# Contracting the last low-part product of two attentions over 64 rows instead of 128

## The chip, the cores and the metric

The kernel runs on one NeuronCore of one Trainium2 chip, as one launch. The metric is device microseconds of that core from launch to end. Three runs of the kernel before gave 2573.17, 2574.00 and 2574.69 us, median 2574.0 us.

## The reference, cut to what matters

The program computes two transformer blocks one after the other on 1024 tokens of width 1024, all in float32. Two attentions lie in them, and the change touches the logits of both and nothing else.

```
# first block: 8 query heads share 2 key heads of width 64
logits = einsum('bqgnd,bqkgd->bqgnk', q, k) * 64 ** -0.5     # then bias, top-k mask, softmax, @ v
# second block (MLA): 4 heads, each a 128-wide part and a shared 64-wide rotary part
s = einsum('bqhd,bkhd->bhqk', q_nope, k_nope) + einsum('bqhr,bkr->bhqk', q_rope, k_rope)
p = softmax(where(mask, s * 192 ** -0.5, neg)); o = p @ v
```

Everything else (the input projections, an HGRN branch, a convolution, the MLP, the second block's projections, pooling branch and layer norm) stands as it was.

## The kernel before, in words

Each engine has its own hand-written instruction stream, and semaphores tie them together. Nothing is reordered by a planner: what stands in a stream is issued in that order.

A float32 matmul on TensorE is done here as a sum of products of split operands. An operand is rounded to a "hi" part (type float32r, one pass through the array) and the remainder is kept as "lo". The large projections (line 708) are hi·hi + hi·lo + lo·hi, each 128 rows by 512 columns.

For a head width of 64 the two parts of the query are stacked into one 128-row operand: rows 0 to 63 are q_hi and rows 64 to 127 are q_lo. That is `qS` in the first attention and the third slot of `q2S` in the second (`qr2` in the code). The key side is stacked too.

- First attention, `logits1` (lines 885 to 897): `kD` holds k_hi twice, in rows 0 to 63 and again in rows 64 to 127, so that one matmul gives q_hi·k_hi + q_lo·k_hi (line 894). `kL` holds k_lo twice and a second matmul adds q_hi·k_lo + q_lo·k_lo (line 896). A query block b of 128 tokens looks at 128·(b+1) keys, in chunks of up to 512 columns, so blocks 0 to 3 have one chunk and blocks 4 to 7 have two; the hi matmuls of all chunks come first and then the lo matmuls. There are 8 blocks of 8 heads, 64 calls. Around them stand, for each head, the transposes of the softmax result (lines 905 and 912, 128 by 128 each) and the product with the values (line 927, 64 columns). Logits are issued three heads ahead in blocks 0 to 3, and one head ahead after that.
- Second attention, `logits2` (lines 1038 to 1049): for each head and each half of 512 keys there are five matmuls in a row, three for the 128-wide part (lines 1044 to 1046), one with `kr_hi` (line 1047) and one with `kr_lo` (line 1048). There are 8 blocks of 4 heads with two halves each, so line 1048 runs 64 times. After them come the transposes of the previous head (line 854) and its product with the values (line 866).

Each matmul of the trace is preceded by a weight load of its stationary operand (the PEld rows).

Before the first attention SyncE loads its operands in this order: `qS` of block 0, `kD` twice, `kL` twice, `toep` (the position bias, which GpSimd waits for at line 660), `qS` of block 1. The semaphore `k_in` counts 16 for each of the four key loads and TensorE waits for 64 (line 938).

Elsewhere in the program two groups of matmuls contract over fewer than 128 rows: the index scores (line 772, 64 rows, in turn from partitions 0 to 63 and 64 to 127) and the bias table (line 781, 32 rows). Both have plain float32 operands, for which each matmul shows in the trace as two passes.

Of the kernel before, what the change touches and what calls it, by code (L numbers as in the profile page):

```python
# [13 lines left out]
F32 = mybir.dt.float32  # L14
# [194 lines left out]
def build(nc, t):  # L209

    with ExitStack() as ctx:  # L211
# [3 lines left out]
        def sem(name):  # L215
            return ctx.enter_context(nc.semaphore(name))

        def at(name, kb, shape, dt=F32):
            return nc.alloc_sbuf_tensor_at(name, shape, dt, offset=BASE + int(kb * 1024))
# [44 lines left out]
        kL = at("kL", 112, [P, 2, S], F32R)  # L264
# [40 lines left out]
        kr_lo = at("kr_lo", 195.5, [P, S], F32R)  # L305
# [27 lines left out]
        k_lo_d = nc.dram_tensor("k_lo_d", (64, 2, S), F32, kind="Internal").ap()  # L333
# [44 lines left out]
        k_in = sem("k_in")  # L378
# [78 lines left out]
        def C(name, rows=P):  # L457
            a, w = CST[name]
            return cst[0:rows, a:a + w]
# [12 lines left out]
        def mpair(key):  # L472
            return pair[2 + MISC[key][0]]

        def s_out(i):
            if i >= N_ATT // 2:
                return pair[2 + i % 2]
            return pair[2 + (i % 4) // 2][:, (i % 2) * HALF:(i % 2 + 1) * HALF]
# [22 lines left out]
        def wait_done(eng, key):  # L501

            s, _, f = MISC[key]
            eng.wait_ge(free[s], f + 1)

        def wait_room(pe, key):
            s, _, f = MISC[key]
            if f > 0:
                pe.wait_ge(free[s], f)

        def R(key):
            return ready[MISC[key][0]]
# [21 lines left out]
        def _(sp):  # L534
# [36 lines left out]
            sp.dma_start(kD[0:64, :, :].bitcast(F32), k_hi_d).then_inc(k_in, 16)  # L571
            sp.dma_start(kD[64:128, :, :].bitcast(F32), k_hi_d).then_inc(k_in, 16)
            sp.dma_start(kL[0:64, :, :].bitcast(F32), k_lo_d).then_inc(k_in, 16)
            sp.dma_start(kL[64:128, :, :].bitcast(F32), k_lo_d).then_inc(k_in, 16)
            sp.wait_ge(skew_out, 16)
            sp.dma_start(toep[:, :, :], bass.AP(skew, 127, [[383, P], [P * 384, HEADS], [1, 256]])) \
              .then_inc(toep_in, 16)
# [40 lines left out]
            for half in range(2):  # L618
                cols = slice(half * HALF, (half + 1) * HALF)
# [76 lines left out]
        def _(pe):  # L696
# [67 lines left out]
            for b in range(2, NB):  # L764
                for h in range(IDX_HEADS):
# [4 lines left out]
                    for c0 in range(0, P * (b + 1), HALF):  # L770
                        c1 = min(c0 + HALF, P * (b + 1))
                        mm = nc.tensor.matmul(mpair(key)[:, c0:c1],
                                              att[lo_p:lo_p + 64, 1 + h // 2, b * P:(b + 1) * P],
                                              ks[:, c0:c1], start=True, stop=True)
                    mm.then_inc(R(key), 1)
            for n in range(3, N_QK):
# [5 lines left out]
                             start=True, stop=True).then_inc(R("bias"), 1)  # L782
# [9 lines left out]
            for key in GATE_PHASE:  # L792
                h = key[1] if len(key) > 1 else None
# [8 lines left out]
                elif key[0] == "lv":  # L802
# [8 lines left out]
                    for c in range(NB):  # L811
                        cc = slice(c * P, (c + 1) * P)
                        mm = nc.tensor.matmul(mpair(key)[:, cc], ks[:, cc], qs[:, cc], start=True, stop=True)  # L813
# [4 lines left out]
                elif key[0] == "dS":  # L818
# [3 lines left out]
                    for c in range(NB - 1):  # L822
                        mm = nc.tensor.matmul(mpair(key)[:, c * P:(c + 1) * P], hkT[:, c, :], hiT[:, c, :],
                                              start=True, stop=True)
                    mm.then_inc(R(key), 1)
                elif key[0] == "o":
# [5 lines left out]
                    for c in range(NB):  # L832
                        out = mpair(key)[:, c * P:(c + 1) * P]
                        mm = nc.tensor.matmul(out, hiT[:, c, :], hattn[:, c, :], start=True, stop=(c == 0))
                        if c:
                            mm = nc.tensor.matmul(out, hS[:, c, :], hqG[:, c * P:(c + 1) * P],
                                                  start=False, stop=True)
# [47 lines left out]
            def logits1(i):  # L885
                b, h = i // HEADS, i % HEADS
                n, out, q = P * (b + 1), s_out(i), qS[:, b % 2, h, :]
                if h == 0:
                    pe.wait_ge(q_block[b % 2], 32 * (b // 2 + 1))
                if i >= 4:  # L890
                    pe.wait_ge(l1_ok, i - 3 if i < N_ATT // 2 else i - 1)
                chunks = [slice(c0, min(c0 + HALF, n)) for c0 in range(0, n, HALF)]
                for c in chunks:
                    nc.tensor.matmul(out[:, c], q, kD[:, h // 4, c], start=True, stop=False)
                for c in chunks:
                    mm = nc.tensor.matmul(out[:, c], q, kL[:, h // 4, c], start=False, stop=True)  # L896
                mm.then_inc(s_ps, 1)

            def turn1(i):
# [35 lines left out]
                                             C("ident"))  # L935
                mm.then_inc(yT_ps, 1)

            pe.wait_ge(k_in, 64)
            pe.wait_ge(unit_out[0], (N_IN + 1) // 2)
            pe.wait_ge(unit_out[1], N_IN // 2)  # L940
            wait_done(pe, ("o", HG_HEADS - 1))
# [2 lines left out]
            for i in range(N_ATT + 1):  # L944
                while i < N_ATT and issued <= ahead(i):
                    logits1(issued)
                    issued += 1
                if i < N_ATT:
                    turn1(i)
                if i >= 1:  # L950
                    values1(i - 1)
                if i % HEADS == 2 and i > HEADS:
                    turn_out1(i // HEADS - 1)
# [19 lines left out]
            for g in range(N_GROUP):  # L973
                n0 = FIRST["mlp"] + 16 * g
                if g == 0:
# [3 lines left out]
                    for half in range(2):  # L979
                        cols = slice(half * HALF, (half + 1) * HALF)  # L980
                        mm = nc.tensor.matmul(mpair("ss1")[:, cols], C("mean1024"), mt[1][:, cols],
                                              start=True, stop=True)
# [11 lines left out]
            for g in range(4):  # L994
# [3 lines left out]
                for half in range(2):  # L998
                    cols = slice(half * HALF, (half + 1) * HALF)
                    mm = nc.tensor.matmul(mpair(key)[:, cols], poolw[:, g, :], u2[:, g, cols],  # L1000
                                          start=True, stop=True)
# [36 lines left out]
            def logits2(b, h, out):  # L1038
                if h == 0:
                    pe.wait_ge(q2_in[b % 2], 32 * (b // 2 + 1))  # L1040
                qh2, ql2, qr2 = (q2S[:, b % 2, k, h, :] for k in range(3))
                for half in range(2):
                    cols = slice(half * HALF, (half + 1) * HALF)
                    nc.tensor.matmul(out[:, cols], qh2, k2[:, 0, h, cols], start=True, stop=False)
                    nc.tensor.matmul(out[:, cols], qh2, k2[:, 1, h, cols], start=False, stop=False)
                    nc.tensor.matmul(out[:, cols], ql2, k2[:, 0, h, cols], start=False, stop=False)
                    nc.tensor.matmul(out[:, cols], qr2, kr_hi[:, cols], start=False, stop=False)
                    mm = nc.tensor.matmul(out[:, cols], qr2, kr_lo[:, cols], start=False, stop=True)
                return mm

            pe.wait_ge(r_hi, 3)
# [1 line left out]
            for h in range(2, 4):  # L1053
                wait_done(pe, ("v2T", h))
            attention(1, MLA_HEADS, P, at2, logits2, lambda kb, h: V2[:, kb, h * P:(h + 1) * P],
                      0, 0)

# [1200 lines left out]
```

## Time and profile before

| | us |
|---|---|
| median of 3 runs | 2574.0 |
| the profiled execution | 2574.69 |
| its span, first to last instruction | 2572.9 |
| TensorE busy / weight loads busy | 2445.7 / 2022.7 |
| VectorE / ScalarE / GpSimd busy | 1281.0 / 558.5 / 803.9 |
| mean granted TensorE clock | 0.979 of full |

The first attention's TensorE work lies from about 877 to 1026 us of the span, the second's from 2281 to 2446 us. A matmul's row has its start and a modelled duration; neighbouring matmuls overlap in that model (a 512-column float32r matmul is shown as 0.39 us while the next one starts 0.23 us later), so the distance between starts says what one costs in a stream. The rows of weight loads (PEld) show when the array accepted a new stationary operand.

### The profile page before, as it was taken

The page shows a single profiled execution, that of the slowest core. Times are in us where ns is not written, and L with a number is a line of the kernel's source. Part 1 is how long each engine was busy: PE and PEld are TensorE (multiplying, and loading weights), DVE is VectorE, ACT ScalarE, POOL GpSimd, SP SyncE. Part 2 cuts the span into 40 slices and gives each one's busy share as a digit, 9 for nine tenths or more (in the row PEclk, how much of TensorE's full clock was granted, in tenths as well). Part 3 has the DMA queues.
Part 4 walks back from the last instruction along what each step waited for, and adds up shares of the span by engine and source line. Part 5 has one row for each costly group of instructions (what it writes and reads, how often), then busy time and mean ns, then how long its engine had stood idle before and what let it go on. Part 6 is the DMA issues. An engine that isn't in the chain of part 4 may idle for free. (4 is left out here: it accounts for less than half of the span.)

```text
span 2572.9 us, 30451 instructions
## 1 busy us (share of the span) xinstructions
PE 2445.7 (95%) x11722; PEld 2022.7 (79%) x11722; DVE 1281.0 (50%) x1639; ACT 558.5 (22%) x686; POOL 803.9 (31%) x741
## 2 busy tenths in 40 slices
PE   6999999989999899999999999999999999789996
PEld 4688878877888789787888888888888877579974
DVE  3699999975546245446541231321335200534378
ACT  3310241022222255211100000000000102334423
POOL 1123323322222364334333333333333331300154
PEclk9999999989999899999999999999999999999998
DMA  3022224642222421443111111111112110221122
GB/s 140 25 90 98 98 79 134 242 142 83 90 107 74 131 66 42 147 139 115 49 49 49 48 44 47 49 49 49 49 49 61 65 49 21 104 76 50 46 69 95
DMA packets 80036, 206.65 MB, mean 80 GB/s; under 512 B 7040, under 2 KB 30600, under 8 KB 79048
## 3 DMA queue, kind: packets, MB, share of 16 engines
q1 hardware_dynamic: 59552, 129.85, 16.0%
q10 hardware_dynamic: 20392, 75.52, 8.4%
q8 instruction: 64, 1.05, 0.2%
q14 instruction: 28, 0.23, 0.0%
HBM read 156.31 MB, written 50.34 MB: 80 GB/s over the span
## 5 line engine op out<-in xcount | busy, mean ns | idle before, releaser
L708 PE MATMUL pair<-actA,w_hi 128*128 128x512 f32 x3040 | 941.5, 391 | 0.0
L708 PEld LDWEIGHTS pair<-actA,w_hi 128*128 128x128 f32 x3040 | 568.8, 188 | 121.1 <-issue 4.8
L708 PE MATMUL pair<-actA,w_lo 128*128 128x512 f32 x1520 | 591.7, 389 | 0.0
L634 POOL TENSOR_TENSOR pad<-pad 128x1 f32<-128x1 f32 x206 | 49.8, 242 | 1636.7 <-PE pair L708 1293.2
L708 PE MATMUL pair<-actB,w_hi 128*128 128x512 f32 x1568 | 484.0, 390 | 0.0
L638 POOL TENSOR_TENSOR w_lo<-raw,w_hi 128x1024 fp32r<-128x1024 f32 (+2 forms) x206 | 475.3, 2307 | 16.5
L708 PEld LDWEIGHTS pair<-actB,w_hi 128*128 128x128 f32 x1568 | 294.4, 188 | 62.2 <-issue 1.4
L708 PEld LDWEIGHTS pair<-actA,w_lo 128*128 128x128 f32 x1520 | 285.3, 188 | 59.6
L708 PE MATMUL pair<-actB,w_lo 128*128 128x512 f32 x784 | 305.0, 389 | 0.0
L636 POOL CAST w_hi<-raw 128x1024 fp32r<-128x1024 f32 (+2 forms) x206 | 204.3, 992 | 0.0
L1893 DVE TENSOR_TENSOR xB<-pair,xB 128x1024 f32 (+1 forms) x40 | 49.0, 1225 | 297.8 <-PE pair L708 273.8
L1643 DVE MAX8 top<-pen 128x8 f32<-128x384 f32 (+5 forms) x192 | 171.7, 894 | 6.4
L708 PEld LDWEIGHTS pair<-actB,w_lo 128*128 128x128 f32 x784 | 147.2, 188 | 30.6
L1645 DVE MATCH_REPLACE8 pen<-top,pen 128x384 f32<-128x384 f32 (+5 forms) x192 | 168.1, 875 | 0.0
L1418 ACT ACTIVATE mt<-mt 128x1024 f32<-128x1024 f32 x32 | 34.0, 1061 | 563.4 <-DVE mt L1922 563.4
L1149 ACT ACTIVATE stage<-pair 128x1024 f32<-128x1024 f32 x52 | 53.3, 1025 | 397.1 <-PE pair L708 358.5
L1922 DVE SCALAR_TENSOR_TENSOR mt<-pair,rstd 128x1024 f32<-128x1024 f32 x32 | 39.2, 1225 | 185.9 <-PE pair L708 176.6
L708 PE MATMUL pair<-ysp,w_hi 128*128 128x512 f32 x336 | 103.3, 389 | 0.0
L1068 PE MATMUL pair<-actB,w_hi 128*128 128x512 f32 x256 | 83.0, 406 | 10.5 <-DVE xB L2079 6.7
L1685 DVE COPY_PREDICATED hattn<-hmask,pair 128x1024 f32<-128x1024 int32 x32 | 43.4, 1357 | 91.4 <-PE pair L813 91.4
L1817 DVE CUSTOM_DVE_ANT_0 Pr<-pair,pslot 128x128 f32<-128x128 f32 (+7 forms) x64 | 48.3, 757 | 75.8 <-PE pair L896 59.5
L726 PE MATMUL pair<-actA,w_hi 128*128 128x512 f32 x192 | 63.9, 416 | 16.3 <-DVE actA L1573 16.3
(285 smaller groups left out, 3068.9 us busy)
## 6 DMA issues: line engine op xcount, KB each, us to landing
raw<-w_in SPq DMA_DIRECT2D x80, 512.0 KB, 3.5
raw<-w_mlp SPq DMA_DIRECT2D x64, 512.0 KB, 3.5
proj<-stage ACTq DMA_DIRECT2D x52, 512.0 KB, 2.6
gates<-proj ACTq DMA_DIRECT2D x24, 512.0 KB, 5.4
raw<-w_out SPq DMA_DIRECT2D x24, 512.0 KB, 3.6
cin<-proj ACTq DMA_DIRECT2D x4, 1536.0 KB, 12.0
raw<-w_up SPq DMA_DIRECT2D x24, 256.0 KB, 2.7
X<-xT SPq DMA_DIRECT2D x8, 512.0 KB, 8.7
```

Source lines behind the costliest of these rows:

```text
L634: nc.gpsimd.tensor_tensor(pad[:, 0:1], pad[:, 1:2], pad[:, 1:2], ALU.add)
L636: nc.gpsimd.tensor_copy(w_hi[:, par, 0:w], raw[:, par, 0:w]).then_inc(w_hi_ok, 1)
L638: nc.gpsimd.tensor_tensor(w_lo[:, par, 0:w], raw[:, par, 0:w], w_hi[:, par, 0:w].bitcast(F32), ALU.subtract).then_inc(w_split, 1)
L708: last = nc.tensor.matmul(pair[par][:, cols], w[:, par, wk], x[:, cols], start=(k == 0 and i == 0), stop=(k == kt - 1 and i == 2))
L726: last = nc.tensor.matmul(pair[par][:, cols], w[:, par, wk], x[:, cols], start=(k == 0 and i == 0), stop=(k == kt - 1 and i == 2))
L1068: mm = nc.tensor.matmul(pair[par][:, 0:HALF], w[:, par, wk], x[:, cols], start=(k == 0 and i == 0), stop=(k == NT - 1 and i == 2))
L1149: nc.scalar.activation(dst, pair[par][:, :], func).then_inc(unit_out[par], 1)
L1643: V.max(top8[:, :], sc).then_inc(topk, 1)
L1645: V.match_replace(sc, top8[:, :], sc, PICKED).then_inc(topk, 1)
L1685: V.copy_predicated(hattn[:, :, :], hmask[:, lv:lv + 1, :].broadcast_to([P, NB, P]), mpair(key)[:, :].rearrange("p (a b) -> p a b", b=P)). ...
L1817: V.tensor_tensor_reduce(Pr[i % 4][:, 0:n], s_out(i)[:, 0:n], pslot[:, i % 3, 0:n], -float(HD) ** -0.5, 3.0e38, ALU.add, ALU.min, low4[:, ...
L1893: V.tensor_tensor(x, pair[par][:, :], x, ALU.add).then_inc(unit_out[par], 1)
```

## The change

The two lo matmuls now read only the first 64 rows of both operands. They compute q_hi·k_lo, and the q_lo·k_lo term is no longer added. The second load of `kL` is dropped, and TensorE waits for three key loads instead of four. No matmul is added, removed or moved on any engine; the number of streamed columns is the same; the first attention's 96 lo matmuls and the second's 64 change from 128 rows to 64.

```diff
             sp.dma_start(kL[0:64, :, :].bitcast(F32), k_lo_d).then_inc(k_in, 16)
-            sp.dma_start(kL[64:128, :, :].bitcast(F32), k_lo_d).then_inc(k_in, 16)
             sp.wait_ge(skew_out, 16)
...
                 for c in chunks:
-                    mm = nc.tensor.matmul(out[:, c], q, kL[:, h // 4, c], start=False, stop=True)
+                    mm = nc.tensor.matmul(out[:, c], q[0:64, :], kL[0:64, h // 4, c], start=False, stop=True)
...
-            pe.wait_ge(k_in, 64)
+            pe.wait_ge(k_in, 48)
...
-                    mm = nc.tensor.matmul(out[:, cols], qr2, kr_lo[:, cols], start=False, stop=True)
+                    mm = nc.tensor.matmul(out[:, cols], qr2[0:64, :], kr_lo[0:64, cols], start=False, stop=True)
```

## Rows read from the trace of the kernel before

**Rows 1.** Busy time, window by window: both attentions.
```profile
core 0: us, PE busy (x) PEld busy (x) DVE busy (x) ACT busy (x) POOL busy (x), PEclk, DMA share, GB/s
877.00:915.00 38.00, 27.53 (x171) 25.76 (x172) 14.02 (x56) 20.39 (x69) 27.53 (x42) 0.76 0.32 99
915.00:1026.00 111.00, 109.66 (x857) 101.93 (x856) 56.81 (x124) 59.86 (x121) 55.73 (x75) 0.99 0.18 50
2281.00:2437.00 156.00, 155.27 (x1056) 140.15 (x1057) 64.55 (x165) 65.50 (x92) 7.08 (x6) 1.00 0.15 45
```
**Rows 2.** Waits: VectorE, 2281 to 2437 us.
```profile
DVE b_L L1782 <- PE pair L1048: 60.3, 25, 15.6
```
**Rows 3.** Line 1048, then line 772: counts, durations min/median/max, first and last start.
```profile
L1048 PEld LDWEIGHTS pair<-kr_lo,q2S x64: 187/188/188, 2281.9 to 2435.8; 128*128 128x128 f32 x64
L772 PEld LDWEIGHTS pair<-att x40: 182/186/187, 76.5 to 101.9; 64*128 64x128 f32 x40
```
**Rows 4.** Line 896 alone, busy time and count (x) in two windows.
```profile
877.00:915.00 38.00, 8.91 (x25) 0.76 0.32 99
915.00:1026.00 111.00, 20.75 (x71) 0.99 0.18 50
```
**Rows 5.** Timeline, weight loads at the second attention: start, us.
```profile
2342.80 0.19 PEld L1044 LDWEIGHTS pair<-k,q2S 128*128 128x128 f32 x1
2342.91 0.19 PEld L1045 LDWEIGHTS pair<-k,q2S 128*128 128x128 f32 x1
2343.15 0.19 PEld L1046 LDWEIGHTS pair<-k,q2S 128*128 128x128 f32 x1
2343.37 0.19 PEld L1047 LDWEIGHTS pair<-kr_hi,q2S 128*128 128x128 f32 x1
2343.60 0.19 PEld L1048 LDWEIGHTS pair<-kr_lo,q2S 128*128 128x128 f32 x1
2343.83 0.19 PEld L1044 LDWEIGHTS pair<-k,q2S 128*128 128x128 f32 x1
```
**Rows 6.** Timeline, matmuls at the same place.
```profile
2343.60 0.39 PE L1047 MATMUL pair<-kr_hi,q2S 128*128 128x512 f32 x1
2343.82 0.39 PE L1048 MATMUL pair<-kr_lo,q2S 128*128 128x512 f32 x1
```
**Rows 7.** Timeline, line 772 (64 rows) to line 708 (128 rows).
```profile
102.82 0.19 PEld L772 LDWEIGHTS pair<-ik_up,att 64*128 64x128 f32 x1 [0.24 <-issue]
103.24 0.59 PE L772 MATMUL pair<-ik_up,att 64*128 64x512 f32 x1
103.76 0.30 PEld L708 LDWEIGHTS pair<-actA,w_hi 128*128 128x128 f32 x2 [0.76 <-issue]
104.10 0.19 PEld L708 LDWEIGHTS pair<-actA,w_lo 128*128 128x128 f32 x1
```
**Rows 8.** Timeline, line 748 (128 rows) to line 772 (64 rows).
```profile
75.49 1.09 PE L748 MATMUL pair<-cst,att 128*128 128x128 f32 x8 [1.11 <-ACT att L1149]
...
76.31 0.27 PE L748 MATMUL pair<-cst,att 128*128 128x128 f32 x1
76.51 0.29 PEld L772 LDWEIGHTS pair<-att 64*128 64x128 f32 x2 [0.17 <-issue]
76.94 0.48 PE L772 MATMUL pair<-att 64*128 64x384 f32 x1
77.29 0.48 PE L772 MATMUL pair<-ik_up,att 64*128 64x384 f32 x1
```
**Rows 9.** Timeline, line 781 (32 rows) to line 708 (128 rows).
```profile
171.47 0.81 PE L781 MATMUL pair<-cst,rb 32*8 32x384 f32 x2
172.21 0.30 PEld L708 LDWEIGHTS pair<-actA,w_hi 128*128 128x128 f32 x2 [0.65 <-issue]
172.55 0.19 PEld L708 LDWEIGHTS pair<-actA,w_lo 128*128 128x128 f32 x1
```
**Rows 10.** Timeline, line 741 (float32, 128 rows) to line 708 (float32r, 128 rows).
```profile
314.64 0.19 PEld L741 LDWEIGHTS pair<-sq,cst 128*128 128x128 f32 x1 [0.24 <-issue]
315.07 0.19 PEld L708 LDWEIGHTS pair<-actA,w_hi 128*128 128x128 f32 x1 [0.24 <-issue]
315.50 0.19 PEld L708 LDWEIGHTS pair<-actA,w_hi 128*128 128x128 f32 x1 [0.24 <-issue]
```
**Rows 11.** DMA issue to landing; waits; lines 660 and 894, first and last start.
```profile
toep<-skew SPq DMA_DIRECT2D x1, 1024.0 KB, 14.5
POOL pslot L660 <- DMA toep<-skew: 25.0, 1, 25.0
PE pair L894 <- ACT rstd L1128: 1.4, 1, 1.4
L660 POOL TENSOR_TENSOR pslot<-penB,toep x64: 423/674/683, 871.7 to 1016.2; 128x256 f32<-128x256 bf16 x56, 128x128 f32<-128x128 bf16 x8
L894 PE MATMUL pair<-kD,qS x96: 220/454/774, 877.4 to 1024.8; 128*128 128x512 f32 x48, 128*128 128x128 f32 x16, 128*128 128x256 f32 x16, 128*128 128x384 f32 x16
```
**Rows 12.** Timeline, one head of block 6 in the first attention.
```profile
983.33 0.19 ACT L1376 ACTIVATION_READ_ACCUMULATOR Pr<-Pr,tiny 128x1 f32 x1
...
984.18 0.60 PE L905 MATMUL pair<-cst,Pr 128*128 128x128 f32 x4
```

## The prediction
> **What bounds the kernel now.** I read the busy times window by window first. The change touches two stretches. From 2281 to 2437 us TensorE is busy 155.27 of 156 us at full clock [rows 1]; VectorE waits 60.3 us there for line 1048 itself [rows 2], so the lo matmul is the last thing a consumer waits for, and every delay in that stream is a delay of the program. From 915 to 1026 us it is the same: 109.66 of 111 us. From 877 to 915 us TensorE is busy only 27.53 of 38 us, as is GpSimd, and the clock is 0.76: this piece has slack, and some of what is added there can vanish in it.
>
> Then the rows of single instructions. In the second attention the weight load of line 1048 starts at 2343.60, in the same moment as the matmul of line 1047, and the matmul of 1048 follows at 2343.82 [rows 5, 6]. So each load of 188 ns is done behind the matmul ahead, and a 512-column matmul costs 0.227 us. A load that is *not* hidden is to be seen at the head of this group: load of 1044 at 2342.80, load of 1045 at 2342.91, of 1046 at 2343.15 [rows 5]. As a load starts when the matmul before it starts, the matmul of 1044 began about 0.11 us after its own load. An uncovered load thus costs 0.11 us.
>
> **What the change does not save.** No instruction of TensorE goes away, the columns stay 512, 384 and so on. A 64-row load took 186 ns against 188 ns for 128 rows [rows 3], and it was hidden anyway. In the index scores 64-row passes of 512 columns follow at 0.42 us (load at 102.82, next matmul at 103.24 [rows 7]), and full-row passes of the same type at 0.43 us (loads at 314.64 and 315.07 [rows 10]): fewer rows do not make a matmul shorter. I set the saving in array time at 0.
>
> **The load that is dropped** frees the queue ahead of `toep`. GpSimd waits for `toep`, gets it 14.5 us after its issue and starts line 660 at 871.7 us; but TensorE's first logits start at 877.4 us, and what they wait for is line 1128 on ScalarE [rows 11]. What hides the earlier landing is this 5.7 us, so it gives nothing; `k_in` is complete before `toep` is, so its smaller count gives nothing either. If that cover were gone, the most it could return is the queue time of half a megabyte, at `toep`'s 14.5 us for 1 MB some 7 us. I take 0.
>
> **The switch between 64 and 128 rows.** This is the only cost I find, and three places of the trace show it.
> - From 64 rows to 128 [rows 7]: the last matmul of line 772 starts at 103.24 and streams 0.43 us, to 103.67. The next load of line 708 starts at 103.76, not at 103.24 where a hidden one would. The second load is at 103.87 (0.30 us for two of 0.19), the third at 104.10. So the first matmul of line 708 began at 103.87. That is 0.20 us after the stream ended: 0.09 until the load was let in, and 0.11 of uncovered load.
> - From 32 rows to 128 [rows 9]: the second pass of line 781 starts at 171.80 (0.81 for two of 0.48) and streams 384 columns, 0.32 us, to 172.12. The next load is at 172.21 and the third at 172.55, so the first matmul ran at 172.32: again 0.09 + 0.11 = 0.20 us.
> - From 128 rows to 64 [rows 8]: the last transpose starts at 76.31 and takes 0.117 (eight in 1.09, of which the last has 0.27), to 76.43. The load comes at 76.51, 0.08 after it; the second pass starts at 76.94, so the first began 0.32 before, at 76.62: 0.19 us.
>
> The control, where only the type changes and the rows stay at 128: the load of line 708 starts at 315.07, with line 741's last matmul, and the next one 0.43 later, in step [rows 10]; and the load at 2342.80 stands beside the matmuls before it. No gap of 0.09. So it is the row count, and not the pair of types, that holds the load back until the array is empty.
>
> The Trainium skill, "TensorEngine Tiling (Array Packing)", section Tiling Modes, says that changing the tiling mode drains TensorE, while changing only the tile does not. By that rule the 0.09 us is a drain and comes at every switch in both directions, as the three rows have it; it speaks against this change, and by it the sum below stands.
>
> **The sum.** Every lo group now lies between full-row work, so each is one round trip: in, and out again, 2 × 0.20 = 0.40 us.
> - Second attention: 64 lo matmuls [rows 3], each alone between line 1047 and either line 1044 (next half) or the transposes of line 854. 64 × 0.40 = 25.6 us, all of it on the bound engine.
> - First attention from 915 us: 71 matmuls of line 896 [rows 4]. 64 of them are the pairs of blocks 4 to 7 (two chunks, one trip), 7 are single, so 32 + 7 = 39 trips: 39 × 0.40 = 15.6 us.
> - First attention up to 915 us: 25 single ones [rows 4]. In full 10 us; TensorE has 10.5 us of idle time there. Ends 0 and 10 us; it lies near what is mostly hidden, and I take a third, 3.3 us.
> - Saving by fewer rows 0, by the DMA 0.
>
> 25.6 + 15.6 + 3.3 = 44.5 us. On the profiled execution, 2574.69 us, this is 2619.2; the median of the runs is 0.7 lower, so 2618.5 us, some 1.7% more. What follows each attention waits for it and would shift as a whole.
>
> **The two ends of that price.** None of the three places shows a single float32r matmul with a switch on both sides. Low: only the 0.09 drain and a partly covered load before the transposes, whose loads are short, 0.30 us a trip: 103 × 0.30 = 31 us, 2605 us. High: each switched load uncovered in its whole 0.19 us, (0.09 + 0.19) × 2 = 0.56 us a trip, 103 × 0.56 + 25 × 0.2 = 63 us, 2637 us. I take 0.40 because three places agree on 0.19 to 0.20 for a switch.
>
> **Rivals.**
> - *One direction only.* The entry could be due to the semaphore wait that stands ahead of line 772, and only the way out costs. For it: both ways out have no open wait, the way in has. Price 0.20 a trip: 103 × 0.20 + 1 to 4 = 23 us, 2597 us.
> - *No switch cost here, the same time.* All three switches have a float32 two-pass matmul on one side; with float32r on both sides the array might take the load early. For it: nothing in the trace has this pair. Against: the control shows no gap from the type alone. Price: 0, and with a DMA less 2574 us.
> - *Faster: half-row matmuls overlap.* In line 772 the upper and the lower half of the rows work beside each other: the fourth pass starts at 77.29, where four passes one after another from 76.62 would have it at 77.58 [rows 8]. So 0.29 of 0.64 us of passes was hidden. If a 64-row matmul let the full-row one behind it start into the free rows in the same share, a 0.227 us matmul would give back 0.10 us: 128 × 0.10 = 13 us, 2561 us. The point from which it decides is whether the load behind line 1048 starts before that matmul has ended; rows 7 and 9 say no, since the full-row load needs the busy rows too.
> - *Heavier.* The late logits also push softmax past its turn, so that TensorE then waits for ScalarE in the first attention: in block 6 ScalarE's exponential ends at 983.52 and its transposes start at 984.18, 0.66 us to spare, less than two trips [rows 12]. Price: with the high end above, 2637 us, or with 0.3 us a head over 39 heads 12 us more, 2631 to 2649 us.
> - *That the change does not do what it says*, that is, the matmuls stay full-row in the array: same as the second rival.
>
> **How the numbers follow.** The forecast (about 0.40 a trip, 2605 to 2632) 0.64; one direction or a smaller fraction, around 2597, 0.12; heavier, 2632 to 2649, 0.10; the same 0.09; faster 0.05. Differences under 0.2% (5 us) cannot be told from none. The range 2592 to 2636 takes in the forecast with both ends of its price and the one-direction case, and leaves out the last two cases and the top of the heavier one. Faster 0.05, same 0.09, slower 0.86.
>
> **What would show it.** In the changed kernel's timeline the load of line 1048's matmul should start about 0.32 us after the start of line 1047's (0.227 + 0.09), not with it, and the load behind it likewise; five matmuls of one half should take 1.13 + 0.40 us. The stretch of the second attention should grow from 156 to about 181 us with TensorE still the one waited for, the first from 149 by 16 to 25 us, and nothing between them. If the loads still start with the matmul before, the step on the switch is wrong and the time is 2574. If the gaps are there but the total grows less than 30 us, something I called bound had slack. If line 905 begins to wait for ScalarE in blocks 3 to 7, the heavier case holds.

## The result and the profile after

The changed kernel takes 2650.4 us (median of 4 runs; before 2573.6): a ratio of 1.0295, 95% interval 1.0275 to 1.0316. It is slower, as forecast, but by some 76 us instead of 44.5, and outside the range of 2592 to 2636 us. Single executions of kernels in which the first attention stays long at the half clock spread widely (one of this kernel took 2725.5 us), so the ratios here rest on those that lie together, and where the profiled execution of a kernel lies apart its own time is given.

The page of the changed kernel: its span, the busy time of each engine, and the clock and busy tenths in 40 slices. Line numbers below are one lower than in the kernel before, as one line is gone.

```profile
span 2648.8 us, 30450 instructions
PE 2530.0 (96%) x11722; PEld 2048.5 (77%) x11722; DVE 1280.2 (48%) x1639; ACT 558.4 (21%) x686; POOL 802.9 (30%) x741
PE   6999999989999999999999999999999999899996
PEclk9999999989999659999999999999999999999998
```

Apart from the dropped load the instructions are the same, and VectorE, ScalarE and GpSimd were busy as long as before. TensorE is shown busy 84 us longer, and in slices 14 and 15 (861 to 993 us) its clock is down to 0.6 and 0.5. The first and last starts of the hi and lo matmuls place the growth (columns: duration ns min/median/max, first and last start us, forms). Changed kernel:

```profile
L893 PE MATMUL pair<-kD,qS x96: 220/475/775, 877.3 to 1072.2; 128*128 128x512 f32 x48, 128*128 128x128 f32 x16, 128*128 128x256 f32 x16, 128*128 128x384 f32 x16
L1043 PE MATMUL pair<-k,q2S x64: 467/496/795, 2330.6 to 2510.6; 128*128 128x512 f32 x64
L1047 PE MATMUL pair<-kr_lo,q2S x64: 491/500/793, 2331.7 to 2511.8; 64*128 64x512 f32 x64
```

The kernel before has 877.4 to 1024.8 in the first attention [rows 11] and, for its last line 1048, 2281.9 to 2435.8 by its weight loads [rows 3]. So the first attention grew from 147.4 to 194.9 us, by 47.5. The second grew from 153.9 (2281.9 to 2435.8) to 180.1 us (2331.7 to 2511.8), by 26.2. Together that is 73.7 of the 75.9 us by which the span grew.

The switch itself, changed kernel, timeline of the second attention (start us, us), matmuls and then weight loads:

```profile
2393.27 0.39 PE L1046 MATMUL pair<-kr_hi,q2S 128*128 128x512 f32 x1
2393.59 0.49 PE L1047 MATMUL pair<-kr_lo,q2S 64*128 64x512 f32 x1
2394.01 0.50 PE L1043 MATMUL pair<-k,q2S 128*128 128x512 f32 x1
...
2393.59 0.18 PEld L1047 LDWEIGHTS pair<-kr_lo,q2S 64*128 64x128 f32 x1 [0.36 <-issue]
2394.01 0.19 PEld L1043 LDWEIGHTS pair<-k,q2S 128*128 128x128 f32 x1 [0.24 <-issue]
2394.12 0.19 PEld L1044 LDWEIGHTS pair<-k,q2S 128*128 128x128 f32 x1
```

Before, the load of the lo matmul started in the same moment as the matmul ahead of it [rows 5, 6]. Now it starts 0.32 us after it, and the load behind it 0.42 us later still. That second distance is 0.11 (the uncovered load) + 0.227 (the stream) + 0.09 (until the next load is let in). From 2392.49, where line 1043 of this half starts, to 2394.01 it is 1.52 us for five matmuls instead of 1.13. A matmul behind a switch has a row that starts with its own load and is 0.49 or 0.50 us long instead of 0.39. So part of the gap at a switch is counted as busy time, and "busy" does not mean "streaming" here.

Now the clock in the first attention. Changed kernel, busy time by window; the third number from the right is the granted clock, 0.50 being the 1.2 GHz level and 1.00 the 2.4 GHz one:

```profile
870.00:880.00 10.00, 8.60 (x31) 5.79 (x29) 2.89 (x7) 3.32 (x4) 1.46 (x4) 0.91 0.40 125
880.00:890.00 10.00, 6.46 (x24) 5.11 (x23) 1.59 (x12) 4.03 (x19) 4.99 (x9) 0.50 0.60 184
890.00:900.00 10.00, 10.00 (x37) 7.62 (x37) 3.40 (x14) 4.45 (x17) 9.49 (x14) 0.50 0.09 29
...
970.00:980.00 10.00, 10.00 (x42) 8.68 (x41) 3.05 (x8) 3.27 (x8) 1.34 (x2) 0.50 0.00 1
980.00:990.00 10.00, 10.00 (x63) 8.58 (x63) 3.79 (x10) 3.36 (x7) 4.38 (x6) 0.80 0.01 2
990.00:1000.00 10.00, 10.00 (x72) 8.13 (x72) 4.13 (x10) 5.21 (x12) 5.27 (x8) 1.00 0.39 105
```

The clock falls at about 880 us, around which TensorE waits, as it did before. Before it was up again by 894 us and, but for a dip at 911 to 918, stayed up: 0.99 on average after 915 us [rows 1]. Here it stays at half until about 984 us, although TensorE shows no idle time from 890 us on. That is the part the forecast did not have.

The clock also dips once at the start of the second attention, where it did not before. Changed kernel, and then the kernel before, from the first logits on:

```profile
2330.00:2340.00 10.00, 9.43 (x23) 5.30 (x24) 1.57 (x4) 1.45 (x3) 0.00 (x0) 0.66 0.00 0
2281.00:2291.00 10.00, 9.27 (x50) 7.68 (x51) 3.83 (x7) 3.38 (x5) 0.00 (x0) 1.00 0.00 0
```

A mean of 0.66 over 10 us is some 7 us at the half clock, in which some 3 us of work is lost (an estimate from these two rows).

### The profile page after: what moved, and what is told of

Its sections match the earlier page's. It is cut to its first block and busy times, and to the rows that moved or that the text cites. A ratio compares the mean times of both kernels' runs of the same rounds, so it can differ in the third digit from the quotient of the medians.

```text
span 2648.8 us, 30450 instructions
## 1 busy us (share of the span) xinstructions
PE 2530.0 (96%) x11722; PEld 2048.5 (77%) x11722; DVE 1280.2 (48%) x1639; ACT 558.4 (21%) x686; POOL 802.9 (30%) x741
## 3 DMA queue, kind: packets, MB, share of 16 engines
q1 hardware_dynamic: 59472, 129.32, 15.6%
## 5 line engine op out<-in xcount | busy, mean ns | idle before, releaser
L707 PE MATMUL pair<-actA,w_hi 128*128 128x512 f32 x3040 | 942.8, 391 | 0.0
L926 PEld LDWEIGHTS pair<-V,PT 128*128 128x128 f32 x576 | 89.5, 237 | 0.0
L926 PE MATMUL pair<-V,PT 128*128 128x64 f32 x576 | 89.3, 312 | 0.0
```

The costliest lines, as they stand in the source:

```text
L707: last = nc.tensor.matmul(pair[par][:, cols], w[:, par, wk], x[:, cols], start=(k == 0 and i == 0), stop=(k == kt - 1 and i == 2))
L926: mm = nc.tensor.matmul(o_out(b)[:, h * 64:(h + 1) * 64], PT[i % 2][:, kb * P:(kb + 1) * P], V1[:, kb, g:g + 64], start=(kb == 0), stop=(k ...
```

## The experiments

All times are medians beside the kernel before on the same chip (2573.9, 2572.7, 2572.6 and 2573.6 us in the four groups).

**The two halves of the change apart.** First attention only:

```diff
+ logits1: matmul(out[:, c], q[0:64, :], kL[0:64, h // 4, c], ...)     # and three key loads
  logits2: matmul(out[:, cols], qr2, kr_lo[:, cols], ...)              # as before
```

> Only the first attention's half of the change (line 896 over 64 rows, three key loads). Theory: a switch costs 0.20 us at full clock, and beside that the first attention stays at the half clock for some 85 us longer than before. Then this part alone costs what its stretch grew by in the changed kernel, 48 us (2619 to 2624 us), with the granted clock near 0.5 until about 984 us. Rival, that the clock follows from something in both attentions together: about 19 us (64 trips, a third of the early ones hidden) and the clock up again by about 920 us.

Measured 2624.8 us, ratio 1.0193 (1.0173 to 1.0213): +51 us. That is three of its five executions (2621.6 to 2624.8 us), whose mean granted clock was 0.963 against 0.979 or 0.980 before (the changed kernel's profile has 0.961). Its profiled execution took 2680.7 us at a mean of 0.939, and shows the same thing at its worst. Window from the first to the last logits of the first attention:

```profile
877.00:1130.00 253.00, 248.77 (x1020) 203.39 (x1020) 72.44 (x178) 79.50 (x189) 83.46 (x117) 0.55 0.13 36
```

Nearly the whole attention ran at the half clock (until about 1109 us), and its logits span 252 us where they take 147 before. The rival with 19 us falls. The long stretch at the half clock comes with the first attention's switches alone.

Second attention only:

```diff
- mm = matmul(out[:, cols], qr2, kr_lo[:, cols], start=False, stop=True)
+ mm = matmul(out[:, cols], qr2[0:64, :], kr_lo[0:64, cols], start=False, stop=True)
```

> Only the second attention's half of the change (line 1048 over 64 rows). Theory: 64 trips of 0.40 us at full clock, 25.6 us, so 2598 to 2601 us, with the clock in the second attention as before. Rival, that a part of the growth is clock here too: over 30 us.

Measured 2598.3 us, ratio 1.0100 (1.0083 to 1.0117): +24.4 us, or 0.38 us for each of 64 trips. 51 + 24.4 make up the 76. Its trace shows the same short dip of the clock at the start (0.66 from 2278 to 2288 us), so some 3 us of the growth is clock here too. In the steady part, line 1045 of the second half follows that of the first after 1.55 us instead of 1.15, so a trip between the two halves costs 0.40 us. From there through the transposes to the next head it is 4.17 us instead of 3.81, so a trip that ends at the transposes costs 0.36.

**Where in the first attention.** 64 rows only from block 3 on, and only in blocks 0 to 2:

```diff
+ nr = 64 if b >= 3 else P        # the complement: b < 3
- mm = matmul(out[:, c], q, kL[:, h // 4, c], start=False, stop=True)
+ mm = matmul(out[:, c], q[0:nr, :], kL[0:nr, h // 4, c], start=False, stop=True)
```

> In the first attention line 896 contracts 64 rows only in blocks 3 to 7 (40 heads), 128 in blocks 0 to 2; second attention unchanged. Theory: the clock rises in blocks 0 to 2 as before and, once up, stays up under the switches, so 40 x 0.40 = 16 us, 2588 to 2592 us. Rival, that a trip in the first attention costs 48/64 = 0.75 us wherever it is: 30 us. Second rival, that the switches pull a clock that is up down again: 30 us or more with a granted clock below 1 after 925 us.

> The complement: line 896 contracts 64 rows in blocks 0 to 2 (24 heads), 128 rows from block 3 on. Theory: the clock stays at half through blocks 0 to 2 and rises soon after the switches end; the early waits of 877 to 915 us hide a part. 10 to 20 us, 2584 to 2594 us, and together with the kernel that switches from block 3 on clearly less than the 48 us of all blocks, since the long stretch at the half clock needs switches in both. Rival with 0.75 us a trip everywhere: 18 us, and the two add up to 48.

Measured: 2584.0 us (ratio 1.0062, 1.0036 to 1.0089) for blocks 3 to 7, and 2586.4 us (1.0056, 1.0039 to 1.0073) for blocks 0 to 2. That is +10.1 and +12.5 us, together 22.6 where both at once cost 51. The parts do not add; some 28 us exist only when switches stand in all blocks. The clock shows how. Busy by window, 64 rows from block 3 on (profiled execution, 2582.6 us):

```profile
890.00:910.00 20.00, 16.95 (x115) 16.16 (x114) 8.86 (x34) 12.29 (x41) 18.11 (x27) 0.84 0.23 66
910.00:930.00 20.00, 20.00 (x132) 16.04 (x131) 8.67 (x24) 12.16 (x31) 14.19 (x22) 0.96 0.21 59
930.00:980.00 50.00, 49.81 (x367) 42.14 (x367) 22.69 (x56) 25.69 (x53) 22.99 (x32) 1.00 0.23 61
```

and 64 rows in blocks 0 to 2:

```profile
910.00:920.00 10.00, 10.00 (x36) 7.68 (x37) 3.07 (x10) 3.64 (x11) 5.84 (x9) 0.50 0.00 0
920.00:930.00 10.00, 10.00 (x41) 8.38 (x41) 2.43 (x7) 3.64 (x10) 3.35 (x6) 0.50 0.33 78
930.00:940.00 10.00, 10.00 (x70) 9.05 (x70) 4.30 (x12) 6.48 (x17) 6.71 (x9) 0.90 0.08 29
```

In these two traces a clock that is up stays up under the switches, and a clock that is down stays down under them. In the second it rises when full-row work begins: block 3's first logits start at 927 us, the clock is up from 932, and 36 to 41 matmuls in 10 us become 70. That a clock which is up always stays up is not shown. Two of the five executions with 64 rows from block 3 on took 2594.9 and 2598.2 us at a mean clock of 0.974 and 0.973, where the other three have 0.979 or 0.980, and of those two there is no trace. The 40 trips at full clock cost 10 us, 0.25 each and not 0.40, which the section on the prediction takes up.

**One block without switches.** Blocks 0, 1 and 3 to 7 over 64 rows, block 2 over 128 (`nr = 64 if b != 2 else P`), the second attention as before; and later the same with the second attention changed too. Both keep the four key loads.

> First attention only: 64 rows in every block but block 2, which contracts 128 rows. Theory: without switches in block 2 the clock comes up there (about 897 to 915 us) and stays up after it, so 56 trips x about 0.40 less what early waits hide, 17 to 24 us, 2591 to 2598 us. Rival, that the clock stays low as long as switches stand in most blocks: 40 to 48 us.

> The changed kernel (with four key loads) but block 2 of the first attention contracts 128 rows again: 8 of 64 heads are undone. Theory: the clock rises in block 2 as it did with the second attention unchanged, and the parts add: 14.5 + 24.4 = 39 us, 2610 to 2615 us. So an eighth of the first attention's edit carries half of the whole loss. Rival: an eighth of the edit gives back an eighth of the 51 us, 2643 us.

Measured 2587.2 us (ratio 1.0052, 1.0035 to 1.0069), +14.5; and with both attentions 2611.0 us (1.0150, 1.0135 to 1.0165), +38.5. The second forecast, 2610 to 2615, held; the first had 2591 to 2598 and was some 4 us too high. Windows of the kernel with the first attention alone:

```profile
900.00:910.00 10.00, 10.00 (x42) 8.91 (x42) 2.60 (x9) 4.46 (x15) 4.16 (x9) 0.50 0.39 106
910.00:920.00 10.00, 10.00 (x76) 9.13 (x75) 5.50 (x17) 6.79 (x20) 9.39 (x15) 0.95 0.10 27
```

The clock is up at about 911 us, in block 2, and holds. Undoing 8 heads of 64 gives back 36 of the first attention's 51 us, and some 38 of the 76 us of the whole change.

**Is it the row count or the division of the array?** Both lo matmuls over 96 rows; half of q_lo·k_lo is left out.

```diff
+ mm = matmul(out[:, c], q[0:96, :], kL[0:96, h // 4, c], ...)
+ mm = matmul(out[:, cols], qr2[0:96, :], kr_lo[0:96, cols], ...)
```

> Both lo matmuls contract over 96 rows instead of 128 (half of q_lo x k_lo is left out). Theory, that what costs is a change of how the array is divided (128 rows against 64), not a smaller number of rows: the weight load of line 1048 starts with the matmul before it, as in the kernel before, and the time is the same as before, 2572 to 2576 us. Rival, that any two unlike row counts cost a switch: as the changed kernel, 2645 to 2655 us.

Measured 2572.3 us, ratio 1.0004 (0.9994 to 1.0013): no difference. The second attention's timeline with 96 rows, a matmul and two weight loads:

```profile
2340.81 0.40 PE L1047 MATMUL pair<-kr_hi,q2S 128*128 128x512 f32 x1
...
2340.81 0.19 PEld L1048 LDWEIGHTS pair<-kr_lo,q2S 96*128 96x128 f32 x1
2341.05 0.19 PEld L1044 LDWEIGHTS pair<-k,q2S 128*128 128x128 f32 x1
```

The load of the 96-row matmul starts with the matmul ahead of it, and the one behind it 0.24 us later. Between 128 and 96 rows there is no switch; between 128 and 64 (or 32, [rows 9]) there is. It also speaks against the change of values as the cause: leaving out half of the products of low parts did nothing to the time. The Trainium skill, "TensorEngine Tiling (Array Packing)", section Tiling Modes, lists divisions by rows into 128, 64 and 32; that 96 rows behave as 128 fits this list.

**Fewer switches, same rows, in the second attention.**

```diff
  for half in range(2):
      ... qh2*k_hi, qh2*k_lo, ql2*k_hi, qr2*kr_hi           # 4 matmuls, 128 rows
+ for half in range(2):
+     mm = matmul(out[:, cols], qr2[0:64, :], kr_lo[0:64, cols], start=False, stop=True)
```

> Second attention only, 64 rows, but the lo matmuls of both halves stand together at the end of a head's logits: one trip a head instead of two. Theory: 32 trips x 0.40 = 12.8 us and the two 64-row matmuls follow each other at 0.23 us without a gap, 2585 to 2589 us. Rival, that each 64-row matmul costs 0.40 us wherever it stands (no overlap within the same rows either): 25 us, as with two trips.

Measured 2582.0 us, ratio 1.0036 (1.0024 to 1.0049): +9.3 us, 3 us below the lower end of what was expected. By the medians that is 0.29 us a trip with a wide interval (6 to 13 us for the 32); in the trace a steady head takes 5.32 us instead of 4.97, 0.35 a trip. Halving the trips took away more than half of the 24.4 us, as the dearer of the two trips went and the clock does not dip at the start (1.00 from 2278 to 2298 us). Timeline of this kernel, matmuls and then loads:

```profile
2394.67 0.39 PE L1047 MATMUL pair<-kr_hi,q2S 128*128 128x512 f32 x1
2394.99 0.73 PE L1050 MATMUL pair<-kr_lo,q2S 64*128 64x512 f32 x2
...
2394.99 0.29 PEld L1050 LDWEIGHTS pair<-kr_lo,q2S 64*128 64x128 f32 x2 [0.36 <-issue]
2395.65 0.42 PEld L854 LDWEIGHTS pair<-cst,b_P 128*128 128x128 f32 x4 [0.37 <-issue]
```

The two 64-row loads are 0.11 us apart (0.29 for two of 0.18), so the second one runs under the first matmul. Within one division there is no gap, even though both matmuls use the same 64 rows. On the way out, the transposes (line 854) wait 0.09 us for the array as any other matmul does, but their own load stays uncovered for only 0.06 us (the next load starts at 2395.71). That is why a trip which ends there costs 0.35 and not 0.40. The Trainium skill, "TensorE: Matmul & The Clock Gate", section Part 3: Packing small matmuls, says in one place that a weight load overlaps a running matmul only when the row groups differ. These rows, and the full-row stream of [rows 5, 6], show the overlap with the same row groups, so for this case the measurement decides against that sentence.

**The dropped load.** The changed kernel with the fourth key load and `wait_ge(k_in, 64)` put back.

> The changed kernel with the fourth key load put back (TensorE waits for 64 again). Theory: the load is hidden, the same time as the changed kernel, 2645 to 2653 us. Rival, that its absence moved the start of the first attention and so the clock: nearer to 2619 us, with the clock up before 940 us.

Its profiled execution took 2650.85 us against 2650.61 of the changed kernel, with the same times in the first attention (877.2 to 1072.6 us for the lo matmuls, against 877.5 to 1072.9). Its other runs took 2633.6, 2703.2 and 2727.3 us. No ratio can be given for such a spread; by the two profiles the load is hidden, and the clock comes up at the same place in both (about 984 us).

**Can added work bring the clock up?** The changed kernel and the kernel before, each hi matmul of the first blocks issued three times:

```diff
+ for _ in range(2 if b < 3 else 0):        # in the kernel before: b < 2
+     matmul(out[:, c], q, kD[:, h // 4, c], start=True, stop=True)
  matmul(out[:, c], q, kD[:, h // 4, c], start=True, stop=False)
```

> The changed kernel with work added: in blocks 0 to 2 of the first attention each hi matmul of line 893 is issued three times (the first two are overwritten by the third). Theory, that gaps at the switches keep TensorE's clock at half: full-row streaming between the switches lets the clock rise before block 3, and the 48 extra matmuls (about 6 to 12 us, much of it in early waits) are paid back by the 25 to 30 us that the half clock costs: 2615 to 2635 us, faster than the changed kernel although it does more. Rival, that the number of switches alone decides, or the early wait: the clock stays at half until about 980 us and the time is 2655 to 2665 us.

> The kernel before with the hi matmul of line 894 issued three times in blocks 0 and 1 (32 extra matmuls of 128 or 256 columns, overwritten). Theory: the clock falls at 880 us because TensorE waits there, which the padding covers in part; if it rises earlier than before, 2568 to 2573 us, otherwise the padding costs 2 to 6 us. Rival, that padding is only cost: 2575 to 2580 us.

The theory of this pair fell. The padded changed kernel took 2655.5 us at best and 2713 as median of 6; its profiled execution (2655.5 us) in windows:

```profile
910.00:920.00 10.00, 10.00 (x33) 7.36 (x34) 2.07 (x7) 2.82 (x9) 3.91 (x5) 0.50 0.27 73
980.00:990.00 10.00, 10.00 (x43) 8.83 (x42) 3.05 (x8) 2.78 (x6) 1.34 (x2) 0.50 0.01 2
```

Two more full-row matmuls for each hi matmul of blocks 0 to 2, between the same switches, did not lift the clock. The padded kernel before took 2573.8 us, ratio 1.0005 (0.9996 to 1.0014): its padding is hidden in waits and gains nothing.

**Fewer switches in both attentions.** In blocks 0 to 3 the logits of two heads are issued together, in the second attention the lo matmuls as above; the control has the same order over 128 rows.

```diff
- logits1(issued); issued += 1
+ if issued + 1 > ahead(i): break             # in blocks 0 to 3
+ logits1(issued, issued + 1); issued += 2    # hi, hi, lo, lo
```

> Both attentions contract the lo matmuls over 64 rows as in the changed kernel, but fewer switches: in blocks 0 to 3 of the first attention the logits of two heads are issued together (hi, hi, lo, lo), and in the second attention the lo matmuls of both halves stand together. 16 + 32 trips in the first attention and 32 in the second instead of 64 and 64. Theory, that the density of switches holds the clock down: it comes up before block 3 (920 us), and the time is 2573 + 9 (second attention) + 10 to 15 = 2592 to 2600 us. Rival, that any 64-row matmul in blocks 0 to 2 holds it down, however few the switches: clock at half until 940 us or later, 2625 us or more.

> Control: the order of grouped_both with all 128 rows and four key loads. If the order by itself changes nothing it takes 2570 to 2577 us, with the clock in the first attention as in the kernel before; if pairing the heads shifts the early waits, a few us either way.

Measured 2603.3 us, ratio 1.0117 (1.0102 to 1.0133), with the profiled execution at 2594.4; the control 2575.8 us, ratio 1.0009 (1.0000 to 1.0018). Windows of the profiled execution with 64 rows:

```profile
890.00:900.00 10.00, 9.65 (x39) 7.99 (x39) 3.21 (x14) 4.79 (x19) 8.27 (x12) 0.50 0.17 46
900.00:910.00 10.00, 9.42 (x59) 7.76 (x58) 3.47 (x14) 5.73 (x20) 6.61 (x11) 0.88 0.39 106
...
877.00:915.00 38.00, 31.48 (x157) 25.77 (x158) 11.88 (x50) 19.26 (x66) 24.52 (x36) 0.69 0.31 92
915.00:1026.00 111.00, 110.58 (x795) 91.36 (x795) 52.90 (x121) 56.01 (x116) 52.40 (x73) 1.00 0.17 48
```

All lo matmuls are over 64 rows here, and the clock is up soon after 900 us, as it is in the control (0.50 from 890 to 900 us and 0.87 from 900 to 910). So in this execution the 64-row matmuls as such do not hold it down; what differs from the changed kernel is how often they are switched to. The other three executions took 2602.2 to 2605.5 us at a mean clock of 0.974 or 0.975 instead of 0.979, so the clock was probably at half for longer in them, of which there is no trace. 46 us of the 76 are gone; the median lies a little above the 2592 to 2600 expected.

## Why the prediction was right in sign and wrong in size

- *Nothing saved by fewer rows, nothing by the DMA.* Held. 64-row loads and streams are as long as full ones, and the two profiles with three and four key loads agree.
- *The switch costs 0.20 us, 0.40 a trip, with float32r on both sides as well.* Held for the trip between two halves, 0.40, and nearly for the one that ends at the transposes, 0.36. The load starts 0.32 us after the matmul ahead, as written. The rivals of one direction, of no cost and of overlap fall with the same rows. That the total of the second attention agrees so well (26.2 us in the profile and 24.4 between medians, against 25.6 forecast) is in part luck: the cheaper trips are made up for by some 3 us of the clock dip at its start, which the forecast did not have.
- *The first attention from 915 us: 39 × 0.40 = 15.6 us on the bound engine.* This is the step that failed: a loss of clock was put at nothing, without a reason. The sum took the clock of the kernel before, 0.99 after 915 us [rows 1], as given. The profile had the sign that it need not be: 0.76 up to 915 us, in just the stretch where the added trips lie closest (25 in 38 us, then 39 in 111). With switches in all blocks the clock did not come back until 984 us. About 28 us belong to this (51 less 22.6 for the two parts apart), and this term was missing from sum, range and rivals.
- *The same term's price at full clock was too high.* 40 trips cost 10 us there, 0.25 each, not 0.40. Every trip in the first attention ends at transposes, so 0.35 is the price where TensorE alone sets the pace. Starts of the hi matmuls in block 7, kernel before and then with 64 rows from block 3 on:

```profile
1013.69 0.70 PE L894 MATMUL pair<-kD,qS 128*128 128x512 f32 x2
1017.27 0.70 PE L894 MATMUL pair<-kD,qS 128*128 128x512 f32 x2
1020.16 0.71 PE L894 MATMUL pair<-kD,qS 128*128 128x512 f32 x2
1024.10 0.71 PE L894 MATMUL pair<-kD,qS 128*128 128x512 f32 x2
```

  A head grew from 3.58 to 3.94 us. Blocks 4 and 5 were not everywhere bound by TensorE's own work. The same in block 4, three starts of each kernel:

```profile
941.78 0.54 PE L894 MATMUL pair<-kD,qS 128*128 128x512 f32 x2
944.09 0.53 PE L894 MATMUL pair<-kD,qS 128*128 128x512 f32 x2
946.73 0.53 PE L894 MATMUL pair<-kD,qS 128*128 128x512 f32 x2
942.38 0.53 PE L894 MATMUL pair<-kD,qS 128*128 128x512 f32 x2
944.97 0.54 PE L894 MATMUL pair<-kD,qS 128*128 128x512 f32 x2
947.55 0.54 PE L894 MATMUL pair<-kD,qS 128*128 128x512 f32 x2
```

  Before, the heads lie 2.31 and 2.64 us apart; with the switches both take some 2.59. The longer head has a short wait ahead of line 905. The waits of the weight loads of the kernel before, 925 to 1000 us, put such waits down to ScalarE in part and give no cause for the others:

```profile
PEld pair L905 <- issue: 2.4, 7, 0.5
PEld pair L905 <- ACT Pr L1376: 1.3, 2, 0.7
```

  So a head without such a wait grew by 0.28 us and one with it not at all. I had read 109.66 busy of 111 us as tight, but a modelled busy time covers such waits.
- *25 early trips, a third of 10 us.* The 24 trips of blocks 0 to 2 cost 12.5 us, not 3.3: in part in the trips, in part because the clock waits until about 932 us to rise, where it was up at 894 before. The idle time of that stretch did not hide them.
- *Heavier, by a wait for ScalarE.* The time went towards this case, but not by its mechanism: from 890 to 1070 us the weight loads of the transposes waited for ScalarE 0.7 us in all, against 2.0 us in the kernel before. TensorE was slower, not starved.

In sum: some 24 us in the second attention, 22.6 us for the first attention's two parts, and some 28 us more that appear only with switches in all of its blocks, through the clock.

## What to carry to other kernels

A matmul over 64 rows in a stream of full-row ones was no cheaper here and cost two gaps. On an engine that is the bound, keep all matmuls at one division of the array (96 rows counted as full here), or collect the odd ones so that there are few switches. When an edit adds gaps to TensorE, look where the clock is already down, since it may then stay down for much longer than the gaps last. Here most of such a loss was undone by freeing one short stretch of the gaps, and not everything had to be undone.

## What the runs showed of the hardware

- The switch: 0.09 us from the end of the stream to the next weight load, plus 0.11 us of that load which nothing covers (0.06 before the transposes), at each change between 128 and 64 rows; the way from 32 rows to 128 shows the same 0.09 and 0.11 [rows 9]. Nothing between 128 and 96 rows (2572.3 against 2572.7 us).
- The granted clock depended on where it stood. At 1.00 it stayed there, in the profiled executions, with one 64-row group a head (every 1.8 to 4.9 us in blocks 3 to 7). At 0.50 it stayed there for some 105 us in the changed kernel and 229 us with the first attention alone, under the same order of work, with TensorE shown busy (a figure that takes in part of the gaps at the switches). Then it rose under that same order too, in block 4 and in block 7. It came back sooner in the first full-row stretch, and in one execution with half as many switches in blocks 0 to 3, but not with three times as many hi matmuls between them. What exactly releases it was not settled; nor was it tried whether the empty array or the idle half of its rows counts.
- The time of a kernel with such a stretch differs between executions (2633.6 to 2727.3 us in four runs, at mean clocks from 0.969 to 0.931), where the kernel before keeps within 9 us in each group of up to 17 runs.
